# Block products in the mixer and output projections, a conv channel tile on other engines, and a loop written out

## The edit

The output projection and the mixer projection form each two-by-two block product from seven block products: sums of blocks of rows and weights are formed on VectorE, and the products are added up there. In the output projection with 16 weight tiles the third and fourth chunk go to another buffer, and the residual rows are loaded behind the weights that are still to come. The third conv channel tile is weighed on ScalarE and summed on GpSimd, and the other two stay on VectorE. In the HGRN heads TensorE's instructions are written out for all 16 heads; ScalarE and VectorE keep their loops.

```diff
+    c = Cut(M.scr[:, TT * D:2 * TT * D])
+    TS = [c(kh * 256, kh) for _ in range(3)]
+        if kt == KI and n - n0 >= 2:
+            return ht_flat(M)[:, CHUNK_W * (n - n0 - 2):CHUNK_W * (n - n0 - 1)]
...
-            for t in range(TT):
-                sp.dma_start(M.h[:, t, :], residual[t * P:(t + 1) * P, :]).then_inc(rows_in, 16)
-            for c in range(chunks):
-                if n0 + c not in M.sent:
-                    dma_chunk(sp, M, W, n0 + c, (n0 + c) % 2, w_out[c])
+            for n in range(n0, n0 + chunks):
+                if n in M.sent:
+                    continue
+                if n - n0 < 2:
+                    dma_chunk(sp, M, W, n, n % 2, w_out[n - n0])
+                else:
+                    sp.dma_start(place(n), w_out[n - n0]).then_inc(late_in[n % 2], 16)
+                if n == n0 + 1:
+                    for t in range(TT):
+                        sp.dma_start(M.h[:, t, :], residual[t * P:(t + 1) * P, :]).then_inc(rows_in, 16)
+            if n0 + 1 in M.sent:
+                for t in range(TT):
+                    sp.dma_start(M.h[:, t, :], residual[t * P:(t + 1) * P, :]).then_inc(rows_in, 16)
...
-            for c in range(chunks):
-                n = n0 + c
-                W.wait(pe, n)
-                w = slot_view(M, n % 2, kt, cols)
-                for t in range(TT):
-                    u = c * TT + t
-                    if u >= 8:
-                        pe.wait_ge(added, u - 7)
-                    for k in range(kt):
-                        last = nc.tensor.matmul(bank(M, u % 8)[:, 0:cols], lhsT=zt[:, k, t * P:(t + 1) * P],
-                                                rhs=w[:, k, :], start=k == 0, stop=k == kt - 1)
-                    last.then_inc(summed, 1)
-                pe.wait_ge(summed, (c + 1) * TT)
-                pe.sem_inc(W.used, 1)
+            def p1(u):
+                if u % (TT // 2) == 0:
+                    loaded(pe, n0 + u // (TT // 2) * chunks // 2)
+                if u >= 2:
+                    pe.wait_ge(mixed, 9 * (u - 2) + 1)
+                block_product(nc, banks(u)[0], a_blocks(u)[0], b_blocks(u)[0]).then_inc(p1_mm, 1)
+
+            def p2(u):
+                pe.wait_ge(kept, u + 1)
+                block_product(nc, banks(u)[0], a_blocks(u)[1], b_blocks(u)[2], True).then_inc(p2_mm, 1)
+            p1(0)
+            p1(1)
+            p2(0)
...
+                pe.wait_ge(row_sums, 4 * u + 1)
+                pe.wait_ge(w_sums, t + 1)
+                if u >= 2:
+                    pe.wait_ge(mixed, 9 * (u - 2) + 8)
+                block_product(nc, d, X, T1).then_inc(p5_mm, 1)
+                pe.wait_ge(row_sums, 4 * u + 2)
+                pe.wait_ge(w_sums, t + 3)
+                block_product(nc, c, Y, T3).then_inc(p7_mm, 1)
+                pe.wait_ge(row_sums, 4 * u + 3)
+                block_product(nc, b, X, T2).then_inc(p6_mm, 1)
+                if u + 2 < UNITS:
+                    p1(u + 2)
+                pe.wait_ge(w_sums, t + 4)
+                pe.wait_ge(mixed, 9 * u + 3)
+                block_product(nc, c, A22, T4, True).then_inc(p4_mm, 1)
+                pe.wait_ge(row_sums, 4 * u + 4)
+                pe.wait_ge(mixed, 9 * u + 4)
+                block_product(nc, d, X, B22, True).then_inc(p3_mm, 1)
+                if u + 1 < UNITS:
+                    p2(u + 1)
+            pe.wait_ge(p3_mm, UNITS)
+            pe.sem_inc(W.used, chunks)
...
+            first_row_sums(0)
+            t1(0)
+            t2_t3(0)
+            t4(0)
             dve.wait_ge(rows_in, 16 * TT)
+            for u in range(UNITS):
+                A11, A12, _, _ = a_blocks(u)
...
+                dve.wait_ge(p2_mm, u + 1)
+                tt(rows(u, 0, 0), rows(u, 0, 0), a, ALU.add).then_inc(mixed, 1)
+                dve.wait_ge(p5_mm, u + 1)
+                dve.wait_ge(row_sums, 4 * u + 1)
+                tt(X, X, A11, ALU.subtract).then_inc(row_sums, 1)
...
+                dve.wait_ge(kept, u + 1)
+                dve.wait_ge(p6_mm, u + 1)
+                tt(u2, u2, b, ALU.add).then_inc(mixed, 1)
+                dve.wait_ge(p7_mm, u + 1)
+                dve.wait_ge(mixed, m + 2)
+                tt(U3, u2, c, ALU.add).then_inc(mixed, 1)
+                dve.wait_ge(mixed, m + 3)
+                tt(U3, U3, d, ALU.add).then_inc(mixed, 1)
+                dve.wait_ge(row_sums, 4 * u + 3)
+                tt(X, A12, X, ALU.subtract).then_inc(row_sums, 1)
+                dve.wait_ge(mixed, m + 4)
+                tt(rows(u, 1, 1), rows(u, 1, 1), U3, ALU.add).then_inc(mixed, 1)
...
+                if u + 1 < UNITS:
+                    first_row_sums(u + 1)
+                dve.wait_ge(p3_mm, u + 1)
+                tt(u2, u2, d, ALU.add).then_inc(mixed, 1)
+                dve.wait_ge(mixed, m + 8)
+                tt(rows(u, 0, 1), rows(u, 0, 1), u2, ALU.add).then_inc(mixed, 1)
...
@@ -1126,7 +1300,9 @@
             project_forget(0, 0, w)
             project_rest(0, 0, w)
             weights_free(0, 0)
-            loop(pe, body)
+            for i in range(HEADS // 2):
+                body(i, 0, i == 0)
+                body(i, 1, False, i == HEADS // 2 - 1)
             pe.wait_ge(st, HEADS * 7)
             square_sum(HEADS // 2 - 1, 1)
...
+    B11, B12, B21, B22 = (M.ht[:, k:k + 4, t:t + 512] for k in (0, 4) for t in (0, 512))
+    TS = [B12] + [c(4 * 512, 4) for _ in range(3)]
+    WS = [c(4 * P, 4) for _ in range(4)]
+    TMP = [c(T), zt_flat(M)[:, (RT + CT) * T:(RT + CT + 1) * T]]
...
-            for j in range(TILES // 4):
-                n = n0 + j
-                W.wait(pe, n)
-                w = slot_view(M, n % 2, KD, 512)
-                for m in range(4):
-                    u = 4 * j + m
-                    if u >= 4:
-                        pe.wait_ge(copied, u - 3)
-                    feature_tile(nc, M, u % 4, w, slice(m * P, (m + 1) * P)).then_inc(summed, 1)
-                pe.wait_ge(summed, 4 * j + 4)
-                pe.sem_inc(W.used, 1)
+            def p1(q):
+                if q % 2 == 0:
+                    W.wait(pe, n0 + q // 2)
+                if q >= 2:
+                    pe.wait_ge(first, q - 1)
+                block_product(nc, banks(q)[0], blocks(q)[0], B11).then_inc(p1_mm, 1)
...
+                if q + 1 < PAIRS:
+                    p1(q + 1)
...
+                pe.wait_ge(w_sums, 4 * q + 2)
+                pe.wait_ge(h_sums, 3)
+                block_product(nc, b, S2, T2).then_inc(p6_mm, 1)
+                pe.wait_ge(w_sums, 4 * q + 3)
+                if q >= 2:
+                    pe.wait_ge(mixed, 5 * (q - 2) + 4)
+                block_product(nc, c, S3, T3).then_inc(p7_mm, 1)
+                if q >= 2:
+                    pe.wait_ge(mixed, 5 * (q - 2) + 5)
+                block_product(nc, d, S1, T1).then_inc(p5_mm, 1)
+                pe.wait_ge(kept, q + 1)
+                block_product(nc, a, a12, B21, True).then_inc(p2_mm, 1)
+                pe.wait_ge(h_sums, 4)
+                pe.wait_ge(mixed, 5 * q + 2)
+                block_product(nc, c, a22, T4, True).then_inc(p4_mm, 1)
+                pe.wait_ge(w_sums, 4 * q + 4)
+                pe.wait_ge(mixed, 5 * q + 3)
+                block_product(nc, d, S4, B22, True).then_inc(p3_mm, 1)
+            pe.wait_ge(p3_mm, PAIRS)
+            pe.sem_inc(W.used, 1)
...
+                for k in range(5 * (q - RW0) + 1, 5 * (q - RW0) + 6):
+                    if q < RW0:
+                        break
+                    if k >= 3:
+                        act.wait_ge(taps[CT - 1], k - 1)
+                    nc.scalar.activation(TMP[k % 2], M.u[:, CT - 1, k:k + T], ACT.Copy,
+                                         scale=taps_w[:, CT - 1, k:k + 1]).then_inc(weighed, 1)
+        @block.gpsimd
+        def _(pool):
+            pool.wait_ge(glu, CT)
+            tap(pool, nc.gpsimd, 0, CT - 1)
+            for k in range(1, CONV_K):
+                pool.wait_ge(weighed, k)
+                pool.wait_ge(taps[CT - 1], k)
+                nc.gpsimd.tensor_tensor(M.conv[:, CT - 1, :], M.conv[:, CT - 1, :], TMP[k % 2],
+                                        ALU.add).then_inc(taps[CT - 1], 1)
+            pool.wait_ge(taps[CT - 1], CONV_K)
...
+            def weight_sums(q):
+                a11, a12, a21, a22 = blocks(q)
...
+                tt(S1, a21, a22, ALU.add).then_inc(w_sums, 1)
+                dve.wait_ge(w_sums, 4 * q + 1)
+                tt(S2, S1, a11, ALU.subtract).then_inc(w_sums, 1)
+                tt(S3, a11, a21, ALU.subtract).then_inc(w_sums, 1)
...
-                for k, a in todo[:8]:
-                    tap(k, a)
-                todo = todo[8:]
-            for k, a in todo:
-                tap(k, a)
...
+            T1, T2, T3, T4 = TS
+            tt(T3, B22, B12, ALU.subtract).then_inc(h_sums, 1)
+            dve.wait_ge(h_sums, 1)
+            tt(T1, B12, B11, ALU.subtract).then_inc(h_sums, 1)
+            dve.wait_ge(h_sums, 2)
```

(304 more changed lines are left out.)

16 lines of the change are left out of this document (2 added, 14 removed).

## What the kernel has to compute

```python
h = h + (m * jax.nn.silu(gate)) @ w_out        # pool_mixer: (1024, 2048) @ (2048, 1024)
u = hn @ w_in                                  # hgrn2_mixer: queries, forget gates, values, gates
h = h + (o * jax.nn.silu(gate)) @ w_out        # hgrn2_mixer: (1024, 2048) @ (2048, 1024)
p = h @ w_in[l]                                # mixer: (1024, 1024) @ (1024, 2560)
q, pc, pr = jnp.split(p, [ATT_WIDTH, ATT_WIDTH + 2 * CONV_WIDTH], axis=-1)
val, gate = jnp.split(pc, 2, axis=-1)
u = val * jax.nn.sigmoid(gate)                 # then 31 taps on each of 384 channels
pf = p + mu[0] * (prev - p) + mu[1] * (nxt - p)  # token shift of pr, 1536 features
x = x + jnp.concatenate([o_att, o_conv, o_rwkv], axis=-1) @ w_out[l]   # (1024, 1024) @ (1024, 1024)
```

## Baseline

| | |
|---|---|
| time, median of 3 (lowest, highest) | 4301.23 us (4298.37, 4303.84) |
| profiled execution, its own time | 4299.68 us |
| span of that profile | 4297.7 us |
| TensorE busy | 3824.5 us (89%) |
| VectorE busy | 1717.6 us (40%) |
| ScalarE busy | 788.6 us (18%) |
| GpSimd busy | 145.6 us (3%) |
| mean granted TensorE clock, share of full speed | 0.937 |

### Profiler output for the unedited kernel

How to read it: one execution, slowest core, us unless ns; L and a number is a source line. 1 busy time by engine, 2 the same in 40 slices (tenths; PEclk the granted TensorE clock), 3 DMA queues, 4 the chain that set the end, 5 groups by cost and what they waited for, 6 DMA issues and landing times. The chain is left out here.

```text
span 4297.7 us, 50703 instructions
## 1 busy us (share of the span) xinstructions
PE 3824.5 (89%) x22070; PEld 2416.3 (56%) x22070; DVE 1717.6 (40%) x2256; ACT 788.6 (18%) x1046; POOL 145.6 (3%) x168
## 2 busy tenths in 40 slices
PE   6999999899999999989969975399997939999996
PEld 3444488445666666667854442298885424444442
DVE  4324400324776666670030875756554160000001
ACT  2000000212444434440020025111011100000001
POOL 0000000000000000000000000201110000000000
PEclk9999999999999999999989996599998959999998
DMA  3011111200000000002121102401101045877876
GB/s 129 30 49 49 39 59 40 79 35 30 30 31 31 30 30 26 21 21 79 40 93 39 39 20 74 138 22 38 39 20 70 35 165 228 317 310 304 328 288 223
DMA packets 83421, 393.79 MB, mean 92 GB/s; under 512 B 17936, under 2 KB 45840, under 8 KB 64656
## 3 DMA queue, kind: packets, MB, share of 16 engines
q1 hardware_dynamic: 78608, 373.91, 22.7%
q0 software_dynamic: 4608, 16.78, 1.5%
HBM read 344.00 MB, written 46.66 MB: 91 GB/s over the span
## 5 line engine op out<-in xcount | busy, mean ns | idle before, releaser
L931 PE MATMUL ps<-sb_ht,sb_ring 128*128 128x512 f32 x1664 | 733.0, 601 | 26.3 <-issue 20.1
L931 PEld LDWEIGHTS ps<-sb_ht,sb_ring 128*128 128x128 f32 x1664 | 319.8, 193 | 426.4 <-issue 426.4
L619 PE MATMUL ps<-sb_ring,sb_zt 128*128 128x256 f32 x2048 | 448.5, 383 | 11.6 <-PEq L154 9.8
L2524 PE MATMUL ps<-sb_zt,sb_scr 128*128 128x512 f32 x1024 | 442.4, 593 | 1.1 <-ACT sb_scr L2588 1.1
L619 PEld LDWEIGHTS ps<-sb_ring,sb_zt 128*128 128x128 f32 x2048 | 392.7, 192 | 68.4 <-issue 15.5
L2524 PEld LDWEIGHTS ps<-sb_zt,sb_scr 128*128 128x128 f32 x1024 | 194.9, 190 | 245.3 <-issue 244.0
L633 DVE TENSOR_TENSOR sb_scr<-ps,sb_scr 128x256 f32<-128x256 f32 (+1 forms) x80 | 38.3, 478 | 530.3 <-PE ps L619 485.9
L2524 PE MATMUL ps<-sb_ring,sb_scr 128*128 128x512 f32 x512 | 227.0, 597 | 13.0 <-ACT sb_scr L2575 7.0
L1034 PEld LDWEIGHTS ps<-sb_ring,sb_ht 128*128 128x128 f32 x2048 | 231.2, 192 | 7.6 <-issue 7.6
L1034 PE MATMUL ps<-sb_ring,sb_ht 128*128 128x128 f32 x2048 | 231.3, 275 | 0.0
L2614 DVE TENSOR_SCALAR sb_scr<-ps,sb_par 128x1024 f32<-128x1024 f32 x16 | 20.5, 1284 | 453.7 <-PE ps L2524 453.7
(11 more groups left out here) (381 smaller groups left out, 5083.9 us busy)
## 6 DMA issues: line engine op xcount, KB each, us to landing
sb_ring<-in_expert_gate SPq DMA_DIRECT2D x32, 2048.0 KB, 14.6
sb_zt<-in_expert_up SPq DMA_DIRECT2D x32, 2048.0 KB, 17.9
sb_zt<-in_expert_down SPq DMA_DIRECT2D x32, 2048.0 KB, 8.1
sb_ring<-in_hgrn_heads SPq DMA_DIRECT2D x16, 1536.0 KB, 6.6
sb_ring<-in_pool_in SPq DMA_DIRECT2D x8, 2048.0 KB, 8.4
sb_zt<-rwkv_operands SPq DMA_DIRECT2D x16, 768.0 KB, 5.1
sb_ring<-in_mix_in SPq DMA_DIRECT2D x5, 2048.0 KB, 8.2
sb_scr<-in_x SPq DMA_DIRECT2D x16, 512.0 KB, 7.4
```

Of the source, the lines that this page charges most:

```text
L619: last = nc.tensor.matmul(bank(M, u % 8)[:, 0:cols], lhsT=zt[:, k, t * P:(t + 1) * P], rhs=w[:, k, :], start=k == 0, stop=k == kt - 1)
L931: last = nc.tensor.matmul(M.ps[:, unit, half * 512:(half + 1) * 512], lhsT=w[:, k, cols], rhs=M.ht[:, k, half * 512:(half + 1) * 512], sta ...
L2524: last = nc.tensor.matmul(M.ps[:, unit, j * 512:(j + 1) * 512], lhsT=lhs[:, k, :], rhs=ww[:, k, :], start=k == 0, stop=k == KD - 1)
```

## Forecast, written ahead of the run

TensorE, busy for 89% of the span, was taken to bound the output projections, mixer projection and HGRN heads; their savings of 42, 30 and 18 us sum to 90, so 4211 us, range 4180 to 4248.

## Timing with the edit

Faster: a run takes 1.5% less time than it did.

The kernel went from 4301.57 us (median of 4 runs) to 4236.85 (4234.41 to 4243.02, 4 runs): the ratio is 0.9852, with a 95% interval of 0.9835 to 0.9869. That is 64.7 us faster, inside the range of the prediction and short of its 90. The profiled execution spans 4234.0 us, 63.7 less than the one before.

A forecast was written before the change was run, and what follows sets the result against it.

The forecast's parts named there:

- Mixer projection, 30 us saved: Mixer projection: 282 us of matmuls become 247, GpSimd's 31 additions fit; 30 of the 35 us taken as saved.
- strongest way to end slower: Mixer's last 170 us: taps and block additions double beside GpSimd, VectorE's 165 us become 290, kernel near 4330; slower 0.04.
- HGRN heads, 18 us saved: HGRN heads: straight code removes TensorE's 20.1 us at issue in five loop iterations; 18 us saved.
- Output projections, 42 us saved: Three output projections: seven products for eight, less waits for residual rows and tails; 15, 21 and 6 us saved, 42 together.

## Review

### Why the prediction was right in its range and wrong in a term

The time fell by 64.7 us, and two things made it: block products in the output projections, and straight code in the heads. With the old output projections put back alone the kernel took 4281.4 us, 45 more than the change; with TensorE's loop put back alone 4273.1, 36 more; with the old mixer stage put back alone 4227.0, 10 less. So the third part, the mixer, lost 10 us. The three add to 71 where 65 were measured, which is within the intervals of single runs (about 7 us each).

- **Mixer projection, 30 us saved: this step failed.** With the third conv tile's taps moved to ScalarE and GpSimd, it gave VectorE 165 us of work beside 172 on TensorE, a near tie, and counted GpSimd's 31 additions as fitting in, at no cost to VectorE. The products did go. But VectorE's taps and weight sums became slower beside GpSimd: 1766 ns for a mean tap in place of 1281, about 1.5 us for two of the four weight sums in place of 0.69. Over the stage's groups with both operands in SBUF and the shift that is 57 us (60 taps 29, weight sums 23, the shifts 5), more than the 40 us of the 31 taps that were moved away. TensorE then waited 23 us for a copy that VectorE held up, lost 9 more at a lower clock, and the stage took 299.3 us, 10 longer than before. With the tile back on VectorE the kernel took 4210.5 us, 26 faster than the change, and the stage 272.6, so that the block products alone gained 16 us there; with GpSimd's additions cut to one column and the rest of the program the same, 4189.5 and the stage 250.8. That the cause is GpSimd's additions is shown by these two; which part of the memory they meet in is not. The prediction's strongest way to end slower had the mechanism, from a copy of 2.26 us beside GpSimd, but gave it weight only if every operation doubled. It hits those that run beside an addition, and that was enough to turn 30 us of gain into 10 of loss. The trace before had a closer hint than the copy: a VectorE operation of 128x1024 in SBUF took 3.42 us beside GpSimd, where another of that size took 1.22 with GpSimd idle.
- The Trainium skill, in "SBUF — State Buffer", section "Who interferes with whom", says that a VectorE instruction with two SBUF inputs contends with a GpSimd instruction that reads SBUF, and that one with at most one SBUF input does not, outside of some fast modes. By that rule the trace agrees: weight sums 2.2 to 2.8 us beside an addition, and 0.68 for the equally large addition with one operand in PSUM. The first operation of the shift (L1778), which has one such input of 1024 columns, grew as well, from 0.75 to 1.03 us in the mean; no run here shows whether it is in such a mode.
- **HGRN heads, 18 us saved: right in mechanism, too small.** The term counted the 20.1 us in which TensorE stood at issue, in five waits at turns of the loop, and nothing for the clock behind them. The stage shrank by 33.4 us over the loop's six turns: the idle time went, and the same matmuls kept TensorE busy for 892.2 us in place of 907.9. In the 8 us behind one of the waits the granted clock had been 0.72 and 0.86. The Trainium skill, in "Runtime: NRT & Kernel Launch", section "Instruction fetch mechanics", has a taken branch, when its target is not among the instructions already fetched, wait until they are fetched. The trace agrees with that, with some 4 us of nothing but issue five times in the loop, and none before the same products in straight code; that the waits were fetches is not shown by a run.
- **Output projections, 42 us saved: right in the sum.** The stages gave 13.6, 20.4 and 4.8 us for a forecast of 15, 21 and 6. The forecast took off waits of TensorE for a sum that VectorE forms only once the residual rows are in; these were smaller than the 11, 4 and 6 us forecast (7.3, 0.5 and 2.7). The slower clock behind them (a product of 5.83 us in place of 3.62) and longer ends took that back: the norm behind the second projection began after 20.2 us of idle, where it was 14.8.

So the gain came out at 65 us for 90: the mixer missed by 40, the heads gave 15 more than forecast, and the output projections 3 less. That the time lies inside the range, 4180 to 4248 us, is in part luck: without the 15 us that the heads gave beyond their term it would have been 4252.

### What to carry to other kernels

Before work moves from VectorE to GpSimd, look for what VectorE will do beside it: operations with both operands in SBUF were stretched to about the length of GpSimd's own, and 40 us moved away cost 57 us of the rest. An engine that is a near tie with the bottleneck has no room for that, and work in order hands its delay on. A wait of TensorE should be priced with the slower clock behind it, and a loop's turn likewise.

### What was not expected of the hardware

Thirty additions on GpSimd of 2.6 to 3.3 us lengthened VectorE's work by 1.9 us each (57 over 30), while their own length grew from 2.34 us to a mean of 2.85 to 2.91: both sides lost. The six turns of TensorE's loop cost 33.4 us, 5.6 each, of which 20.1 us in all were idle time at issue.
